# Stick-breaking attention with all five heads taken together through each function, instead of head by head with two buffers

## The diff under test

The five heads get a buffer of each kind and a PSUM bank each (0, 1, 2, 3 and 5; the sums of a head overwrite its scores). TensorE makes all five scores first. ScalarE takes all five heads through Abs and Exp, then all five through Ln, and the final Exp of each head comes between its later pieces. VectorE splits a head's addition and its final masks into two steps that belong to different iterations. The 21 pieces are dealt out as 4, 3, 3, 3, 2, 2, 2, 2 instead of seven times 3.

```diff
-PACE = dict(..., stick=3)
+PACE = dict(..., stick=(4, 3, 3, 3, 2, 2, 2, 2))
...
+        sb_L = [work[:, SBW * h:SBW * (h + 1)] for h in range(HS)]
+        sb_a = [work[:, SBW * (HS + h):SBW * (HS + h + 1)] for h in range(HS)]
+        sb_z = [ps[:, bank, :] for bank in (0, 1, 2, 3, 5)]
...
 # TensorE
+                    for h in range(HS):
+                        z(h)
+                    quota = iter(PACE["stick"])
+                    beside.go(next(quota))
                     for h in range(HS + 2):
                         if h < HS:
-                            z(h)
-                        if 1 <= h <= HS:
-                            acc(h - 1)
+                            acc(h)
                         if h >= 2:
                             pv(h - 2)
-                        beside.go(PACE["stick"])
+                        beside.go(next(quota))
...
 # ScalarE
-                    for h in range(HS + 1):
-                        if h < HS:
-                            logs(h)           # Abs, Exp, Ln
-                        if h >= 1:
-                            weight(h - 1)     # Exp
-                        beside.go(PACE["stick"])
-                    beside.go(PACE["stick"])
+                    for h in range(HS):
+                        take("stick_z")
+                        link(A(sb_L[h], sb_z[h][:, 0:SBW], ACT.Abs, scale=SCALE))
+                        i = A(sb_L[h], sb_L[h], ACT.Exp, scale=-1.0)
+                    link(i)
+                    for h in range(HS):
+                        A(sb_L[h], sb_L[h], ACT.Ln, bias=1.0).then_inc(sem("stick_L"), 1)
+                    quota = iter(PACE["stick"])
+                    beside.go(next(quota))
+                    for h in range(HS):
+                        beside.go(next(quota))
                         take("stick_arg")
+                        A(sb_a[h], sb_a[h], ACT.Exp).then_inc(sem("stick_exp"), 1)
+                    for n_d in quota:
+                        beside.go(n_d)
...
 # VectorE
-                    for h in range(HS + 1):
+                    quota = iter(PACE["stick"])
+                    beside.go(next(quota))
+                    for h in range(HS + 2):
                         if h < HS:
                             logs(h)
-                        if h >= 1:
-                            weight(h - 1)
-                        beside.go(PACE["stick"])
+                        if 1 <= h <= HS:
+                            argument(h - 1)
+                        if h >= 2:
+                            weight(h - 2)
+                        beside.go(next(quota))
```

More of the change, by code:

```diff
@@ L43 @@
 PJ_LATER = ((902, 1414), (1414, 1926), (390, 902), (0, 390))
-PACE = dict(prepare=7, latent=(3, 2), turn_index=2, index=(3, 3, 3, 3, 3, 3), softmax=3, item=(1,), stick=3)
+PACE = dict(prepare=7, latent=(3, 2), turn_index=2, index=(3, 3, 3, 3, 3, 3), softmax=3, item=(1,), stick=(4, 3, 3, 3, 2, 2, 2, 2))
 MOD = 256
@@ L1134, in z @@
                     def z(h):
-                        Z = ps[:, h % 2, :]
+                        Z = sb_z[h]
                         q, k = TT[rows_of(h), 6 + h // 2, :], TT[rows_of(h), 9 + h // 2, :]
@@ L1141, in acc @@
                         take("stick_l1")
-                        A, l1 = ps[:, 2 + h % 2, :], sb_l1[h % 2]
+                        A, l1 = sb_z[h], sb_L[h]
                         mm(A[:, 0:P], cc("after"), l1[:, 0:P])
@@ L1149, in pv @@
                         take("stick_a")
[L1150 to L1153, removed]
+                        a, v = sb_a[h], [PJ[:, c, VB + HD * h:VB + HD * (h + 1)] for c in range(NB)]
+                        y = [ps[:, 4 if h < 4 else 0, 2 * HD * (h % 4) + HD * b:2 * HD * (h % 4) + HD * (b + 1)] for b in range(NB)]
                         mm(y[0], a[:, 0:P], v[0])
@@ L1395, in _ @@
                 elif kind == "stick":
-                    def logs(h):
+                    for h in range(HS):
                         take("stick_z")
[L1398 to L1403, removed]
-                        take("stick_arg")
-                        if h >= 2:
-                            take("stick_pv")
-                        A(sb_a[h % 2], sb_a[h % 2], ACT.Exp).then_inc(sem("stick_exp"), 1)
-                    for h in range(HS + 1):
-                        if h < HS:
-                            logs(h)
-                        if h >= 1:
-                            weight(h - 1)
-                        beside.go(PACE["stick"])
-                    beside.go(PACE["stick"])
-                    take("stick_pv", 2)
+                        link(A(sb_L[h], sb_z[h][:, 0:SBW], ACT.Abs, scale=SCALE))
[7 more added lines that the diff above has]
+                        beside.go(next(quota))
+                        take("stick_arg")
+                        A(sb_a[h], sb_a[h], ACT.Exp).then_inc(sem("stick_exp"), 1)
+                    for n_d in quota:
+                        beside.go(n_d)
                 elif kind == "conv":
@@ L1826, in logs @@
                     def logs(h):
+                        z, l1, ls = sb_z[h][:, 0:SBW], sb_L[h], sb_a[h]
                         take("stick_L")
-                        z, L, l1, ls = ps[:, h % 2, 0:SBW], sb_L[h % 2], sb_l1[h % 2], sb_ls[h % 2]
                         link(V.tensor_scalar(ls, z, SCALE, 0.0, ALU.mult, ALU.min))
-                        link(V.tensor_tensor(ls, ls, L, ALU.subtract))
+                        link(V.tensor_tensor(ls, ls, l1, ALU.subtract))
                         link(V.scalar_tensor_tensor(out=l1, in0=z, scalar=-SCALE, in1=ls, op0=ALU.mult, op1=ALU.add))
@@ L1833, in logs, with argument, done @@
                         V.tensor_tensor(l1[:, SEQ:SBW], l1[:, SEQ:SBW], before, ALU.mult).then_inc(sem("stick_l1"), 1)
+                    def argument(h):
+                        take("stick_acc")
+                        V.tensor_tensor(sb_a[h], sb_z[h][:, 0:SBW], sb_a[h], ALU.add).then_inc(sem("stick_arg"), 1)
                     def weight(h):
[L1836 to L1840, removed]
                         take("stick_exp")
+                        a = sb_a[h]
                         V.tensor_tensor(a[:, 0:P], a[:, 0:P], before, ALU.mult)
                         V.tensor_tensor(a[:, SEQ:SBW], a[:, SEQ:SBW], before, ALU.mult).then_inc(sem("stick_a"), 1)
-                    for h in range(HS + 1):
+                    quota = iter(PACE["stick"])
+                    beside.go(next(quota))
+                    for h in range(HS + 2):
                         if h < HS:
                             logs(h)
-                        if h >= 1:
-                            weight(h - 1)
-                        beside.go(PACE["stick"])
-                    def done(h0, h1):
+                        if 1 <= h <= HS:
[3 more added lines that the diff above has]
+                        beside.go(next(quota))
+                    def done(h0, h1, bank):
                         V_ = PJ[:, :, QB + HD * h0:QB + HD * h1].rearrange("p b (h d) -> p h b d", d=HD)
-                        return V.tensor_copy(V_, ps[:, 4, 0:2 * HD * (h1 - h0)].rearrange("p (h b d) -> p h b d", b=NB, d=HD))
+                        return V.tensor_copy(V_, ps[:, bank, 0:2 * HD * (h1 - h0)].rearrange("p (h b d) -> p h b d", b=NB, d=HD))
+                    take("stick_pv", HS - 1)
+                    done(0, 4, 4)
                     take("stick_pv")
[L1856 to L1859, removed]
+                    done(4, HS, 0)
                 elif kind == "conv":
```

## The program it belongs to

```python
def stick_breaking_attention(q, k, v):        # per head, query blocks of 128
    z = jnp.einsum('bqhd,bkhd->bhqk', q[:, start:end], k[:, :end]) * scale
    mask = s_pos[None, :] < t_pos[:, None]
    log_1m = jnp.where(mask, jax.nn.log_sigmoid(-z), 0.0)
    acc = lax.cumsum(log_1m, axis=3, reverse=True) - log_1m
    a = jnp.where(mask, jnp.exp(jax.nn.log_sigmoid(z) + acc), 0.0)
    out = jnp.einsum('bhqk,bkhd->bqhd', a, v[:, :end])
```

## Where the time went without the edit

| | us |
|---|---|
| time before, median of 3 runs | 2727.57 (2719.63 to 2734.49) |
| time of the profiled execution | 2722.63 |
| its span in the trace | 2720.4 |
| TensorE matmul busy | 2548.5 (94%) |
| VectorE busy | 1612.4 (59%) |
| ScalarE busy | 1171.8 (43%) |
| mean granted TensorE clock | 0.972 |

### Profiler output for the unedited kernel

The page is one execution under the profiler, slowest core; times in us unless marked ns, Lnnn a source line. Parts: engine busy times, 40 slices in busy tenths (PEclk is TensorE's granted clock), DMA queues, the critical chain, the costliest instruction groups (busy, mean ns, idle before and its releaser), DMA issues.

```text
span 2720.4 us, 32546 instructions
## 1 busy us (share of the span) xinstructions
PE 2548.5 (94%) x11821; PEld 2084.5 (77%) x11821; DVE 1612.4 (59%) x1695; ACT 1171.8 (43%) x1354; POOL 1329.9 (49%) x691
## 2 busy tenths in 40 slices
PE   7998998999999899889999998999999999999998
PEld 6886766788788776678878877787778878877786
DVE  5776445666666544566656664654666466455554
ACT  4445344444444434544443443345343444353433
POOL 4993110499897211039959979820059069000000
PEclk9999999999999999999989999999999999998999
DMA  7764323566576432258757869845167567643553
GB/s 244 228 217 135 109 90 112 182 219 230 185 233 203 146 104 94 97 188 265 257 192 257 259 160 255 248 152 168 38 207 253 188 206 242 200 156 108 178 185 108
DMA packets 312481, 496.11 MB, mean 182 GB/s; under 512 B 14478, under 2 KB 221610, under 8 KB 312266
## 3 DMA queue, kind: packets, MB, share of 16 engines
q1 hardware_dynamic: 289306, 412.54, 46.7%
q0 software_dynamic: 22800, 81.35, 10.5%
q10 hardware_dynamic: 288, 1.05, 0.1%
HBM read 493.83 MB, written 1.05 MB: 182 GB/s over the span
## 4 chain that ended last, share of the span: by engine, by line
PE 83%; DVE 7%; ACT 4%; DMA 3%; issue 2%; DVEq 1%; ACTq 0%; SPq 0%; PEldq 0%
PE ps L760 79%; DMA raw<-in_ffn_w_dram 3%; DVE wlo L437 2%; PE ps L966 2%; ACT whi L424 1%; DVE HTlo L1582 1%; PE ps L852 1%; DVEq L356 1%; DVE arena L1576 1%; PE ps L845 0%; PE ps L937 0%; DVE HTlo L1444 0%; ACT arena L1230 0%; ACT L1400 0%; PE ps L780 0%
## 5 line engine op out<-in xcount | busy, mean ns | idle before, releaser
L437 DVE TENSOR_TENSOR wlo<-raw,whi 128x2048 fp32r<-128x2048 f32 (+5 forms) x405 | 1080.4, 2670 | 557.3 <-ACT whi L424 555.2
L760 PE MATMUL ps<-whi,HThi 128*128 128x512 f32 (+2 forms) x2360 | 957.0, 405 | 63.6 <-ACT arena L1230 20.9
L424 ACT ACTIVATE whi<-raw 128x2048 fp32r<-128x2048 f32 (+4 forms) x405 | 753.1, 1861 | 495.7 <-PE ps L760 420.4
L760 PE MATMUL ps<-whi,HTlo 128*128 128x512 f32 (+2 forms) x2360 | 930.1, 394 | 0.0
L760 PE MATMUL ps<-wlo,HThi 128*128 128x512 f32 (+2 forms) x2360 | 930.0, 394 | 0.0
L760 PEld LDWEIGHTS ps<-whi,HThi 128*128 128x128 f32 x2360 | 452.1, 192 | 168.8 <-issue 26.4
L760 PEld LDWEIGHTS ps<-wlo,HThi 128*128 128x128 f32 x2360 | 451.4, 191 | 96.4
L760 PEld LDWEIGHTS ps<-whi,HTlo 128*128 128x128 f32 x2360 | 453.1, 192 | 85.3
L692 POOL TENSOR_TENSOR arena<-arena 128x1024 f32<-128x1024 f32 (+1 forms) x170 | 487.8, 2869 | 9.7
L682 POOL TENSOR_TENSOR arena<-arena,cond 128x1024 f32<-128x1024 f32 x184 | 448.6, 2444 | 31.9 <-DMA arena<-in_mod_w_dram 24.3
L667 POOL DMA_DIRECT2D arena<-in_mod_w_dram x144 | 113.5, 789 | 472.4 <-DVEq L356 386.2
(11 more groups left out here) (199 smaller groups left out, 1641.8 us busy)
## 6 DMA issues: line engine op xcount, KB each, us to landing
raw<-in_ffn_w_dram SPq DMA_DIRECT2D x330, 512.0 KB, 4.7
raw<-in_w_ffn_gu_dram SPq DMA_DIRECT2D x176, 512.0 KB, 4.7
arena<-in_mod_w_dram POOLq DMA_DIRECT2D x144, 512.0 KB, 4.8
raw<-in_w_ffn_down_dram SPq DMA_DIRECT2D x88, 512.0 KB, 4.4
raw<-in_w_in_dram SPq DMA_DIRECT2D x40, 1024.0 KB, 5.0
raw<-in_even_w_in_dram SPq DMA_DIRECT2D x12, 1024.0 KB, 5.0
raw<-in_conv_w_in_dram SPq DMA_DIRECT2D x12, 1024.0 KB, 5.1
raw<-in_w_out_dram SPq DMA_DIRECT2D x8, 1024.0 KB, 5.1
```

What stands on the lines that cost most here:

```text
L424: i = nc.scalar.activation(whi[0:rows, r, a:b], raw[0:rows, r, a:b], ACT.Copy)
L437: i = nc.vector.tensor_tensor(wlo[0:rows, r, a:b], raw[0:rows, r, a:b], whi[0:rows, r, a:b].bitcast(F32), ALU.subtract)
L760: return nc.tensor.matmul(o, lhsT, rhs, start=first, stop=last)
```

## A guess before measuring

TensorE, busy 94% of the span, was taken to bound the kernel. Of 14.5 us lost per layer (10.5 stops, 4 slow clock), 5 would remain: 9.5 saved per layer, 19 in all, giving 2709 us, range 2699 to 2721.

## Timing with the edit

Change in run time: -1.0%.

The changed kernel takes 2699.03 us (median of 4 runs, 2695.86 to 2702.51) against 2727.22 us for the kernel before in 4 runs: a ratio of 0.9897, 95% interval 0.9867 to 0.9927, 28 us less. The profiled execution's span fell from 2720.4 to 2694.0 us, 26.4 us.

A forecast was written before the change was run, and what follows sets the result against it.

The forecast's parts named there:

- stopped at the start of a group: Stick stages: TensorE waits for ScalarE's copy of the last projection group out of PSUM, 10.8 and 10.1 us per layer.
- a copy that no longer stands behind a chain of engines: ScalarE's copy leaves the ScalarE-VectorE chain of a head's functions; table loads fall from nearly two per head to two per layer.
- idle time falls from 10.5 to 3.5 us per layer: TensorE's stops in a stick stage: about 3.5 us remain, including the copy's own 1.3 us at each of two group ends.
- The wait before the first sums: At the stage's start, TensorE waits under 1 us after its five scores and four pieces.
- the 10 us forecast: At the stage's start: ScalarE's Abs, Exp, load and first Ln take 8 us; VectorE's logs of head 0 add 2.4.
- slow clock falls from 4 to 1.5 us per layer: After each stop about 10 matmuls last 0.63 us instead of 0.39, some 2 us per stop; perhaps 1.5 us remains.
- the scores, counted as 5 x 0.89 us before and after: TensorE's five scores at the stage's start, 0.89 us each, within its 10 us of work there; no saving counted.
- The feared other side: ScalarE's 10 us opening block delays weight splits; TensorE runs dry, 8 us more per layer, 2743 us; over 0.5% slower: chance 0.05.

## Looking back

### Why the prediction came out right, and which of its terms were off

Main cause: in the stick stages (the stick-breaking attention of each layer, run between pieces of a long projection) TensorE hardly waits any more for ScalarE to copy a finished group of the projection out of PSUM. Those waits fell from 10.8 and 10.1 us in the two layers to 1.4 us each, and the matmuls no longer run slowly behind them. Of the 25.7 us that the two stages became shorter in the profiled executions, 11.8 are idle time of TensorE (new waits of 3.7 us for VectorE in each layer are already taken off), 6.6 the long matmuls (those of the projection, 128x512), 5.0 the scores, and 2.3 the sums and the products with v.

- **That TensorE is stopped at the start of a group because ScalarE's copy of the last one is late: right.** Moving ScalarE's pieces ahead of a head's last Exp in the kernel before, one line, halved the wait (10.8 to 5.2 us) and the kernel took 0.9959 of its time. Taking the table loads out of the old order instead, with an Exp in the place of Ln, left 6.8 us of it. Both together left 2.7 us, the copy's own time twice, and a first stage of 47.1 us where it had been 58.6 and is 46.5 in the changed kernel.
- **That the change helps by fewer table loads and by a copy that no longer stands behind a chain of engines: right, and neither alone is enough.** With the heads one by one through Abs, Exp and Ln in the changed kernel, 8 table loads more per layer ahead of the first copy, TensorE stood still for 14.4 us and the kernel took 1.0019 of the time before. With as many loads put into ScalarE's idle time the kernel took 0.9912 of the time before, nearly as in the change (0.9897). A load costs here what it delays. The Trainium skill, page "ScalarE: Activation LUTs", section "Table sets: the hidden batching unit", advises to batch activation calls by table set. The 14.4 us stop with the heads one by one agrees; the kernel with the loads in idle time shows where the advice brings little.
- **That idle time falls from 10.5 to 3.5 us per layer: nearly.** The idle time fell by 6.4 and 5.5 us instead of 7. The wait before the first sums was put under 1 us and is 2.1: ScalarE and VectorE took the 10 us forecast, but TensorE was through with its scores and pieces after 7.9 us, not 10. A second wait of this kind, 1.5 us, was not foreseen, while one of the two group ends has no stop for the copy, which ran during that wait.
- **That slow clock falls from 4 to 1.5 us per layer: too small a gain.** The granted clock in the stages went from 0.91 and 0.86 to 1.00. The long matmuls alone gained 3.0 and 3.6 us, the sums and products with v 0.6 and 1.7 more, so 3.5 and 5.3 us in all where 2.5 was forecast. Not quite all of it is clock: in the kernel before with ScalarE's pieces moved ahead and without the table loads, also at 1.00, the sums and products still took 7.8 us against 7.4.
- **The term that was mis-sized: the scores, counted as 5 x 0.89 us before and after.** In a row they take 2.1 us, one by one between pieces 4.3 us (5.0 at the slower clock). That is 2.2 and 2.9 us per layer which the sum left out, 0.7 of the 2.9 being clock. With one piece between each two scores of the changed kernel they took 4.28 us again. But the 2.2 us did not bring the first sums forward: these started 9.98 us after the first score, when VectorE's logs were done, and TensorE waited 2.1 us for them. With scores of 4.3 us that wait would be nearly nothing and the stage about as long, an estimate from these rows. So what makes the stage shorter than forecast is in the main the slow clock, forecast at 1.5 us and gone, and a first wait that was put at up to 1 us.

Sum per layer: forecast 7 + 2.5 + 0 = 9.5 us; measured 6.4 + 3.5 + 2.2 = 12.1 and 5.5 + 5.3 + 2.9 = 13.7 us (13.65 before rounding), together 25.7 of the 26.4 us between the spans. The predicted 2709 us is 10 us above the 2699.03 measured, which lies 0.03 us inside the range of 2699 to 2721: two of the four runs were below 2699, so it was partly luck that the range held. The feared other side, weight splits held back until TensorE runs dry, did not come: TensorE's stops in the changed stage were for VectorE's logs and masks (2.1 and 1.5 us), the copy (1.4) and ScalarE's queue at the stage's end (1.7), none for a split.

### What to carry to other kernels

Where an engine does two jobs in a fixed order, look at what stands ahead of the piece that the bounding engine waits for: a chain across engines and a table load are two forms of the same lateness, and each must go for the stop to go. Count loads by what they delay, not by their number. Small matmuls side by side take TensorE less time than one group between long ones, but that shortens the stage only where the engine does not then wait for the next result, as it did here. Count for every stop taken away the slow clock behind it as well. And when one wait is removed, look for the next: here it is VectorE's, 3.7 us per layer.

### What was not expected of the hardware

Small products are dearer one by one. Four matmuls of 64 rows by up to 256 columns between long ones take 0.82 us in the timeline from their start to the next long matmul's; twenty in a row take 2.12 us, 0.42 per four. Why was not tried.

The clock does not follow from the stops alone. With stops of 2.1, 1.4 and 1.5 us the changed kernel ran its stages at a granted 1.00; with 2.1, 1.4 and 1.7 us, and loads in ScalarE's idle time, at 0.96, each in one execution. With stops of 2.7 and 2.5 us, in the kernel before with ScalarE's pieces moved ahead, about as much slow clock was left as with 4.6 and 6.2: the long matmuls took 33.5 and 33.3 us, against 30.3 at a granted 1.00. What decides between 1.2 and 2.4 GHz at such short stops is open.

A table load holds ScalarE for 1.28 us and, where no other engine is waited for, the next function begins 0.01 to 0.02 us later (a load from 403.54 to 404.82 us, its Exp at 404.84, in the kernel with loads in idle time). The Trainium skill, page "ScalarE: Activation LUTs", section "What ACT_TABLE_LOAD costs", puts a switch at about 2.66 us with a drain of 1380 ns; no such drain shows in these rows, and the measured 1.28 us is what this case goes by.
